# Sums for the layer norm split by VectorE into a rounded and a low part, two reduced passes each in place of one float32 product

### Which function is being tuned?

```python
def _layer_norm(x, g, b):
    mu = jnp.mean(xf, axis=-1, keepdims=True)
    var = jnp.mean(jnp.square(xf - mu), axis=-1, keepdims=True)
    y = (xf - mu) * lax.rsqrt(var + LN_EPS)
    return (y * g + b).astype(x.dtype)

def _modulate(x, mods, i):
    return x * (1.0 + mods[:, :, 3 * i + 1]) + mods[:, :, 3 * i]

def _post_norm(x, y, mods, i, res_w, ln_g, ln_b):
    return _layer_norm(ALPHA * x + res_w * mods[:, :, 3 * i + 2] * y, ln_g[i], ln_b[i])

for l in range(DEPTH):                      # DEPTH = 2
    y = _ffn_sublayer(y, mods, 0, ...)      # layer norm at the end
    y = mixing sub-layer                    # layer norm at the end
    y = _ffn_sublayer(y, mods, 2, ...)      # layer norm at the end
```

### What was edited?

In the five boundaries the product of `ones` with a float32 sum is replaced. VectorE's last addition of each sum becomes three instructions (`split_sum`): the sum rounded to float32r (`sum_hi`), the subtraction of that from the running total, and the addition of the last block to it, rounded (`total_lo` or `sqtotal_lo`, in the place of `total` and `sqtotal`). Each waits for the one before. TensorE multiplies both parts by `ones_r`, a float32r view of the same `ones`, in two passes that accumulate. The mean of half 0 is moved from behind block n = 0 to behind n = 1, and its variance from behind n = 3 to behind n = 4. The functions of the sixth layer norm keep their float32 products, with `ones_r` viewed as float32.

```diff
+        ones_at = -(-nc.sbuf_base // 32) * 32
         ones = sb("ones", [P, P])
+        ones_r = nc.alloc_sbuf_tensor_at("ones_r", [P, P], F32R, offset=ones_at)
...
+        sum_hi = at("sum_hi", 33280, [P, 2, HT], F32R)
+        sum_lo = (at("total_lo", 46080, [P, 2, HT], F32R), at("sqtotal_lo", 48640, [P, 2, HT], F32R))
...
             def mean_of(u):
                 pe.wait_ge(s_sum, C["sum"].next())
-                pe.matmul(bank(u, 0, 0, HT), ones[:, :], total[:, half_no[0], :], start=True,
+                pe.matmul(bank(u, 0, 0, HT), ones_r[:, :], sum_hi[:, half_no[0], :], start=True, stop=False)
+                pe.matmul(bank(u, 0, 0, HT), ones_r[:, :], sum_lo[0][:, half_no[0], :], start=False,
                           stop=True).then_inc(s_mean, 1)
...
             def variance_of(u):
                 pe.wait_ge(s_sqsum, C["sqsum"].next())
-                pe.matmul(bank(u, 1, 0, HT), ones[:, :], sqtotal[:, half_no[0], :], start=True,
+                pe.matmul(bank(u, 1, 0, HT), ones_r[:, :], sum_hi[:, half_no[0], :], start=True, stop=False)
+                pe.matmul(bank(u, 1, 0, HT), ones_r[:, :], sum_lo[1][:, half_no[0], :], start=False,
                           stop=True).then_inc(s_var, 1)
...
-                            if h == 1 and n == 0:
+                            if h == 1 and n == 1:
                                 mean_of(un)
-                            if h == 1 and n == 3:
+                            if h == 1 and n == 4:
                                 variance_of(un)
...
+            def split_sum(which, h, acc, x):
+                hi = sum_hi[:, h, :]
+                link(dve.tensor_tensor(hi, acc, x, ALU.add))
+                link(dve.tensor_tensor(acc, acc, hi.bitcast(F32), ALU.subtract))
+                return dve.tensor_tensor(sum_lo[which][:, h, :], acc, x, ALU.add)
...
                     link(dve.tensor_tensor(acc, acc, x0, ALU.add))
-                    i = dve.tensor_tensor(acc, acc, x1, ALU.add)
                     if pair < KD // 2 - 1:
-                        link(i)
+                        link(dve.tensor_tensor(acc, acc, x1, ALU.add))
                     else:
-                        mark(i, "sum")
+                        mark(split_sum(0, h, acc, x1), "sum")
...
-                    i = dve.tensor_tensor(acc, sq[:, 0, :] if k == 1 else acc, sq[:, k % 4, :], ALU.add)
                     if k == KD - 1:
-                        mark(i, "sqsum")
+                        mark(split_sum(1, h, acc, sq[:, k % 4, :]), "sqsum")
...
-            dve.memset(ones[:, :], 1.0 / D)
+            dve.memset(ones[:, :], 1.0 / D).then_inc(s_ones, 1)
+            dve.wait_ge(s_ones, 1)
+            dve.tensor_copy(ones_r[:, :], ones[:, :])
```

More of the change, by code:

```diff
@@ L360, in build @@
         s_sqsum = sem("square_sum_ready")
+        s_ones = sem("ones_set")
         s_lastadd = sem("last_squares_added")
@@ L613, in last_mean @@
                 pe.wait_ge(s_sum, C["sum"].next())
-                mm = pe.matmul(bank(u, 0, 0, last_width(h)), ones[:, :], last_total[:, last_cols(h)], start=True,
+                mm = pe.matmul(bank(u, 0, 0, last_width(h)), ones_r[:, :].bitcast(F32), last_total[:, last_cols(h)], start=True,
                                stop=(h == 0))
@@ L617, in last_mean @@
                     pe.wait_ge(s_lastx, 2)
-                    mm = pe.matmul(bank(u, 0, 0, last_width(h)), ones[:, :], X[:, KD - 1, last_cols(h)], start=False,
+                    mm = pe.matmul(bank(u, 0, 0, last_width(h)), ones_r[:, :].bitcast(F32), X[:, KD - 1, last_cols(h)], start=False,
                                    stop=True)
@@ L626, in last_variance @@
                     pe.wait_ge(s_sqsum, C["sqsum"].next())
-                    mm = pe.matmul(out, ones[:, :], last_sqtotal[:, last_cols(h)], start=True, stop=True)
+                    mm = pe.matmul(out, ones_r[:, :].bitcast(F32), last_sqtotal[:, last_cols(h)], start=True, stop=True)
                 else:
@@ L630, in last_variance @@
                         pe.wait_ge(s_lastadd, i + 1)
-                        pe.matmul(out, ones[:, :], last_sq[1][:, 2 * i, :], start=(i == 0), stop=False)
+                        pe.matmul(out, ones_r[:, :].bitcast(F32), last_sq[1][:, 2 * i, :], start=(i == 0), stop=False)
                     C["sqsum"].next()
@@ L634, in last_variance @@
                         pe.wait_ge(s_sq, DEPTH * PER_LAYER["sq"] - 1 + i)
-                        mm = pe.matmul(out, ones[:, :], last_sq[1][:, KD - 2 + i, :], start=False, stop=(i == 1))
+                        mm = pe.matmul(out, ones_r[:, :].bitcast(F32), last_sq[1][:, KD - 2 + i, :], start=False, stop=(i == 1))
                 mm.then_inc(s_var, 1)
@@ L1889, in add @@
                         dve.wait_ge(s_added, C["added"].at())
-                    i = dve.tensor_tensor(acc, sq[:, 0, :] if k == 1 else acc, sq[:, k % 4, :], ALU.add)
                     if k == KD - 1:
-                        mark(i, "sqsum")
+                        mark(split_sum(1, h, acc, sq[:, k % 4, :]), "sqsum")
                     else:
-                        mark(i, "added")
+                        mark(dve.tensor_tensor(acc, sq[:, 0, :] if k == 1 else acc, sq[:, k % 4, :], ALU.add), "added")
                 for k in range(KD):
@@ L2531, in _ @@
                 ffn(l, 2)
-            C["dve"].next(2 * KD + 1)
+            C["dve"].next(2 * KD + 9)
             check_counts(C.values())
@@ L2542 @@
     pt=UNITS, ptc=UNITS, o=UNITS // 2, of=UNITS // 2, fill=2 * PIECES, fev=2 * PIECES, fhi=16, mix=1, mrg=2 * KD, kv=64,
-    ada=3 * ADA_SUB, dve=336, wraw=8 * TILES, whi=TILES, wsum=8 * SEVEN, ophi=12 * SEVEN, opsplit=12 * SEVEN,
+    ada=3 * ADA_SUB, dve=360, wraw=8 * TILES, whi=TILES, wsum=8 * SEVEN, ophi=12 * SEVEN, opsplit=12 * SEVEN,
     prod=14 * SEVEN, snap=8 * SEVEN, late=2 * SEVEN, hsum=4 * SEVEN, hhi=4 * SEVEN, add=4 * SEVEN, tsum=48, thi=8, tlow=8)
```

### What does the profiler show before the change?

The page is one execution under the profiler, slowest core; times in us unless marked ns, Lnnn a source line. Parts: engine busy times, 40 slices in busy tenths (PEclk is TensorE's granted clock), DMA queues, the critical chain, the costliest instruction groups (busy, mean ns, idle before and its releaser), DMA issues.

```text
span 2615.5 us, 46071 instructions
## 1 busy us (share of the span) xinstructions
PE 2588.3 (99%) x18038; PEld 2546.6 (97%) x18038; DVE 2039.8 (78%) x3855; ACT 1088.0 (42%) x1954; POOL 0.2 (0%) x4
## 2 busy tenths in 40 slices
PE   8999999999999999999999999999999999999998
PEld 7999999988999999999999999999999999999997
DVE  6787986877665888798689888777776668987877
ACT  5245253545221624525352534535442235253453
POOL 0000000000000000000000000000000000000000
PEclk9999999999999999999999999999999999999998
DMA  7333422322433132342223242222323322324321
GB/s 294 133 110 121 154 96 97 121 82 87 146 117 108 65 129 97 108 149 80 98 103 115 89 153 105 96 98 109 116 97 121 120 82 96 113 97 145 113 97 57
DMA packets 61674, 295.36 MB, mean 113 GB/s; under 512 B 6992, under 2 KB 15440, under 8 KB 37968
## 3 DMA queue, kind: packets, MB, share of 16 engines
q1 hardware_dynamic: 35280, 211.09, 22.4%
q10 hardware_dynamic: 26240, 82.22, 8.9%
HBM read 289.62 MB, written 6.82 MB: 113 GB/s over the span
## 4 chain that ended last, share of the span: by engine, by line
PE 96%; DVE 2%; ACT 1%; DMA 1%; issue 0%; SPq 0%; ACTq 0%; DVEq 0%
PE psum L845 10%; PE psum L850 10%; PE psum L849 10%; PE psum L555 5%; PE psum L557 5%; PE psum L558 5%; PE psum L600 4%; PE psum L603 4%; PE psum L604 4%; PE psum L1146 3%; PE psum L1148 3%; PE psum L1149 3%; PE psum L704 2%; PE psum L709 2%; PE psum L708 2%; PE psum L723 1%
## 5 line engine op out<-in xcount | busy, mean ns | idle before, releaser
L850 PE MATMUL psum<-Th,w_lo 128*128 128x320 f32 x1024 | 316.4, 309 | 0.0
L845 PE MATMUL psum<-Th,w_hi 128*128 128x320 f32 x1024 | 316.3, 309 | 0.0
L849 PE MATMUL psum<-Tl,w_hi 128*128 128x320 f32 x1024 | 316.1, 309 | 0.0
L1207 ACT ACTIVATE w_hi<-w_raw 128x2048 fp32r<-128x2048 f32 x96 | 183.5, 1911 | 252.5 <-DVE acc L1813 117.7
L555 PE MATMUL psum<-Hh,w_hi 128*128 128x320 f32 x896 | 277.1, 309 | 0.8 <-DVE w_lo L1730 0.5
L558 PE MATMUL psum<-Hh,w_lo 128*128 128x320 f32 x896 | 276.7, 309 | 0.0
L557 PE MATMUL psum<-Hl,w_hi 128*128 128x320 f32 x896 | 276.6, 309 | 0.0
L1730 DVE TENSOR_TENSOR w_lo<-w_raw,w_hi 128x2048 fp32r<-128x2048 f32 x96 | 219.7, 2288 | 65.1 <-ACT w_hi L1207 64.6
L845 PE MATMUL psum<-Uh,w_hi 128*128 128x320 f32 x768 | 237.5, 309 | 0.0
L849 PE MATMUL psum<-Ul,w_hi 128*128 128x320 f32 x768 | 237.2, 309 | 0.0
L850 PE MATMUL psum<-Uh,w_lo 128*128 128x320 f32 x768 | 236.6, 308 | 0.0
(11 more groups left out here) (351 smaller groups left out, 7159.2 us busy)
## 6 DMA issues: line engine op xcount, KB each, us to landing
w_raw<-in_wstream SPq DMA_DIRECT2D x184, 1024.0 KB, 4.8
ada_w<-in_ada ACTq DMA_DIRECT2D x145, 512.0 KB, 3.4
first_w<-in_ada_first SPq DMA_DIRECT2D x8, 512.0 KB, 11.3
first_w<-in_ada SPq DMA_DIRECT2D x7, 512.0 KB, 15.2
gath<-in_rpb SPq DMA_DIRECT2D x16, 192.0 KB, 5.0
G<-gath ACTq DMA_DIRECT2D x4, 768.0 KB, 4.8
X<-in_xT SPq DMA_DIRECT2D x8, 320.0 KB, 15.6
yT<-X SPq DMA_DIRECT2D x8, 192.0 KB, 1.9
```

The source lines that it names most:

```text
L845: m1 = pe.matmul(out, hi[:, k, :], rh, start=(start and k == 0), stop=False, skip_group_check=not start)
L849: pe.matmul(out, hi[:, k, :], rl, start=False, stop=False, skip_group_check=not start)
L850: mm = pe.matmul(out, lo[:, k, :], rh, start=False, stop=(k == 3), skip_group_check=not start)
L1207: act.activation(hi, w_raw[:, r, :, :], ACT.Copy).then_inc(s_whi, 1)
```

### How long did it take before?

| | us |
|---|---|
| median of 3 runs | 2619.82 (2618.11 to 2620.25) |
| the profiled execution, its own time | 2617.24 |
| its span, first to last instruction | 2615.5 |
| TensorE matmul busy | 2588.3 (99%) |
| TensorE weight load busy | 2546.6 (97%) |
| VectorE busy | 2039.8 (78%) |
| ScalarE busy | 1088.0 (42%) |
| granted TensorE clock, mean | 0.997 |

### Faster or slower?

The kernel now needs 0.93% more time.

The changed kernel takes 2643.78 us (median of 5 runs, 2642.70 to 2646.14) against 2618.11 (5 runs, 2617.49 to 2620.25): slower, ratio 1.0093, 95% interval 1.0082 to 1.0105. The forecast was 2641, the range 2630 to 2649. The profiled execution took 2643.51, its span is 2641.7.

A forecast was written before the change was run, and what follows sets the result against it. VectorE was taken to bound the stretch inside each boundary, TensorE the bulk. Three FFN boundaries (13.9) and two mixing ones (7.4) add 21.3 us: 2617.24 becomes 2638.5 profiled, 2641 for the median, range 2630 to 2649.

The forecast's parts named there:

- What bounds: At a boundary VectorE has no slack but 0.21 us from half 0's reciprocal to half 1's sum of squares, about 35 us.
- What TensorE saves: Each replaced product on TensorE costs 0.245 us less, 4.9 us in all for 20 products.
- The price of a split: Two more dependent additions on VectorE add 1.06 us per sum, with bounds of 0.8 and 1.2.
- The variance 3.03 us later: In each boundary the moved half-0 variance comes out 3.03 us later, and VectorE's reciprocal and queue move with it.
- The idle time ahead of the reciprocal: VectorE's wait for the variance of half 0 stays at 3.49 us in all five boundaries.
- Waits of TensorE: At an FFN boundary, 1.3 us ahead of `both` (starting 0.89 later), 0.8 for the next low tile, 3.5 before half 1's variance.
- The sum: Three FFN boundaries at +4.63 us make 13.9, two mixing boundaries at +3.70 make 7.4, together +21.3 us.
- rival C: TensorE's new waits also lower its granted clock: one to five falls, +1.7 to +8.5 us; two or more falls, chance 14%.
- The limit of 1.7 us for a fall: One clock fall on TensorE lasts 3.4 us at half clock, so it loses at most 1.7 us.
- A: Rival: only TensorE's busy time counts and the waits are covered, giving 2614.9 us, faster; chance 5%.
- B: Rival: the move of the half-0 products is harmless, only the splits show, +6.9 us, 2626.7; chance 11%.
- D: Rival: each product on `ones_r` costs 0.53 us more instead of 0.245 less, 11.7 more, 2652.8; chance 2%.

The follow-up runs named there:

- Experiment 2: The kernel before, with only mean and variance of half 0 moved to n = 1 and n = 4, no splits: 2632.33 us against 2619.77, ratio 1.0049.
- Experiment 3: The kernel before, with splits and two-pass products for half 0 alone, at the old places: 2617.76 us against 2619.77, ratio 0.9993.
- experiment 7: The changed kernel with the mean of half 0 back behind n = 0, its variance left behind n = 4: 2645.28 us against 2617.80 before, ratio 1.0100.
- experiment 6: The changed kernel with unneeded matmuls (fillers) ahead of the half-1 variance, 22 in an FFN boundary, 13 in a mixing one: 2639.73 us against 2617.80 before.
- experiment 1: The changed kernel with both half-0 products at their old places, behind n = 0 and n = 3: 2626.79 us against 2619.77 before, ratio 1.0024.
- experiment 4: The kernel before, with splits and two-pass products for half 1 alone, at the old places: 2626.03 us against 2619.77, ratio 1.0028.
- experiment 5: The changed kernel with the squares of half 1 not split and a float32 product for their variance: 2639.04 us against 2617.80 before, ratio 1.0079.

### Why was the prediction right, and where it was off?

- **What bounds.** Right, and the step that mattered: VectorE's timeline is closed from the reciprocal of half 0 to the sum of squares of half 1. Experiment 2 shows it with no other edit. Besides the wait of 0.21 the stretch before has two stops of 0.14 (ahead of the first and the last addition of squares); they are still there after the change, so they were no slack.
- **What TensorE saves.** 0.245 us per product. Experiment 3 gives -0.44 to -0.48 for two products in four boundaries, so 0.22 to 0.24 each. The last one's -0.28 has the addition that starts late; why it does isn't known.
- **The price of a split.** 1.06 taken, 1.05 in the trace.
- **The variance 3.03 us later.** Measured 3.02. The price of the place of the mean, which the sums took as none, is none (experiment 7).
- **The idle time ahead of the reciprocal.** Wrong, though harmless: the text said it stays 3.49, it became 2.18. VectorE reaches it 3.28 + 1.06 = 4.34 later and leaves it 3.03 later, so it shrinks by 1.31. The prediction had both numbers; its sentence on the idle time didn't draw the conclusion.
- **Waits of TensorE.** `both` starts 0.94 to 0.95 later in the FFN boundaries for 0.89, but 1.18 and 1.29 in the mixing ones. In the second of these the reciprocal of half 0 starts 0.34 later in its boundary than in the first (47.59 us from its start against 47.25), though the root ahead of it starts at the same place (46.60 and 46.62); with fillers it is the same, and there the two boundaries end 0.35 apart, at 3.87 and 3.52, around the 3.70 forecast. Why it starts late no run shows. In the first, `both` starts 0.32 behind the end of the weight tile that it is put down to (0.10 in the FFN boundaries), so something else that isn't known ended that wait. The wait for the variance is 3.35 us by the starts (901.92 + 0.147 to 905.42) for 3.5, and the variance itself is where it was forecast: 905.42 is 83.98 behind the boundary's start, the forecast's 900.82 is 84.00.
- **The sum.** 21.3 forecast, 21.2 measured with the clock kept up (experiment 6). The waits of the changed kernel give an estimate of the same: 23.3 us of idle time, 16 x 0.16 to count it by the starts, less 4.9, and 5.0 for the falls make 26.0 of the 26.2.
- **The clock (rival C).** This is the term that was off, and what happened in the profile is rival C, which had 14%. I counted on none or one fall and took 2641; the profile of the changed kernel has falls in three boundaries, worth 5.0 us, which make the 26.2 of the table and its 2643.51. The step that failed is the reason against C, that TensorE is fully busy ahead of the new waits: in experiment 1 it was too, and the clock fell. The limit of 1.7 us for a fall was wrong as well: the clock stayed low for 3.4 us in two boundaries, but for 6.8 in one, which cost 2.5. That the waits of 2 us can bring a fall was in the count of one to five; the mixing boundary of layer 0 had one, as experiments 1, 4 and 5 had.
- **Luck.** 2641 came within 2.8 us of 2643.78 partly by luck. It was reckoned from a median before of 2619.82, of three runs; the five runs beside the changed kernel have 2618.11, and the sum from there is 2639.4, 4.4 too low. The change itself was forecast as 21.3 and is 25.7 by the medians, 26.2 by the table.
- **Rivals A, B, D.** A falls with experiment 2. B's price for the splits, 6.9, is what experiment 4 gives (by boundary 1.6 and 1.06), but the move adds to it. D falls by the passes' starts (856.64, 856.79).

### What carries over to other kernels?

Before moving a small product on the busiest engine by a few steps, look at who stands idle for its result and how long that engine's queue is closed behind it: the idle time in front of a wait is room for work ahead of it, and none for a later release. The same edit, two additions more on VectorE, cost nothing in front of that wait and its full length behind it. When TensorE was never idle and gets a wait of even 2 us, count a possible fall of its clock with it (1.0 to 2.5 us here), and compare boundary by boundary in the profiles where whole times spread by as much as the effect.

### What did the runs show that I had not expected?

Waits of 2 us sometimes take the clock down. In the FFN boundaries whose longest wait was 2.0 us (experiments 1 and 4), one of three had a fall in each; the stretch that followed ran at 0.50 and 0.52 of full clock, and the fall cost 1.5 us. With 2.1 us (experiment 5) two of three had one, and with 2.0 us one of the two mixing boundaries of the changed kernel. In experiment 2, with waits of 1.3 and 1.6 us, there was none in its three. The same wait of 3.2 us by the profile (changed kernel) brought a fall of 6.8 us, one of 3.4 us and none in its three FFN boundaries, and experiment 7 repeats this. What decides between boundaries that look alike, no run shows.

```profile
2178.00:2188.00 10.00, 8.00 (x54) 7.74 (x54) 9.62 (x23) 5.46 (x11) 0.00 (x0) 1.00 0.56 209
2188.00:2191.40 3.40, 3.40 (x15) 3.40 (x14) 3.33 (x5) 0.43 (x2) 0.00 (x0) 0.52 0.00 0
```

(Stretches of experiment 4, last FFN boundary: 8.0 us of TensorE busy in 10, then half clock.) And matmuls that nobody needs, put into such a wait, kept the clock up in all five boundaries at no cost in the profile.
